# Sample convolution on GpSimd, running tap sums in PSUM, a projection in four banks, and other banks for the first two expert blocks

## The edit

- GpSimd computes the convolution of the samples for all four groups (products, then a tree of adds); DVE keeps only the prompt's taps, all 31 in each group, and its two running sums lie in PSUM banks 6 and 7. TensorE's nine taps are gone.
- The projection uses banks 0 to 3 only, half by half: each half waits for the evacuation of the same half of the chunk before.
- ScalarE takes the root of each tile of x by itself, and DVE makes each tile's diagonal as it comes; the loads of the small vectors are issued by ScalarE's queue.
- Three pool halves run ahead of the layer norm's transposes, one behind them and one behind the transposes back (before: four ahead, one behind).
- Block 0 has its x in `h_hi`/`h_lo`, block 1 accumulates in banks 0 to 3, so the transposes for block 1 run inside block 0; block 2's x goes through banks 6 and 7.
- The last down product goes to banks 4 and 5, and its input is split into two halves, ahead of the evacuation of the block before on ScalarE.

```diff
+            def convolve_samples(q):
+                g.wait_ge(s_glu, q + 1)
+                if q:
+                    g.wait_ge(s_pg, 13 * q)
+                ws = cwT[:, q:q + 1, :].to_broadcast([P, NB, TAPS])
+                for t in range(NT):
+                    g.tensor_tensor(taps_s[:, :, t, :], glu_s[:, q, :, t:t + TAPS], ws, ALU.mult).then_inc(s_pg, 1)
+                g.wait_ge(s_pg, 13 * q + 8)
+                flat = taps_s.rearrange("p b t k -> p (b t) k")
+                g.tensor_tensor(flat[:, :, 0:15], flat[:, :, 0:15], flat[:, :, 16:31], ALU.add).then_inc(s_pg, 1)
+                g.wait_ge(s_pg, 13 * q + 9)
+                for i, w in enumerate((8, 4, 2)):
+                    g.tensor_tensor(flat[:, :, 0:w], flat[:, :, 0:w], flat[:, :, w:2 * w], ALU.add).then_inc(s_pg, 1)
+                    g.wait_ge(s_pg, 13 * q + 10 + i)
+                g.tensor_tensor(sum_s[:], flat[:, :, 0], flat[:, :, 1], ALU.add).then_inc(s_pg, 1)
+                g.wait_ge(s_pg, 13 * q + 13)
+                g.tensor_scalar(conv[:, q, SEQ:T], sum_s[:], convb[:, q:q + 1], None, ALU.add).then_inc(s_convs, 1)
+
+            g.wait_ge(s_small, 5)
+            convolve_samples(0)
+            g.wait_ge(s_ev, 2 + G)
+            newest_rows(0, u_s, PB)
+            for q in range(1, G):
+                convolve_samples(q)
+            newest_rows(1, glu_s, CB)
...
+            act.activation(out=ss[:, 1, :], in_=ss[:, 0, :], func=ACT.Sqrt).then_inc(s_ss, 1)
+            act.wait_ge(s_ss, 1)
             for j in range(J):
+                r = rows[j]
                 act.wait_ge(s_x[j], 16)
-                act.activation(out=junk[j % 2][0:rows[j], :], in_=h[0:rows[j], j, :], func=ACT.Square,
-                               accum_out=ss[0:rows[j], 0, j:j + 1]).then_inc(s_ss, 1)
-                act.wait_ge(s_ss, j + 1)
-            act.activation(out=ss[:, 1, :], in_=ss[:, 0, :], func=ACT.Sqrt, scale=1.0 / D, bias=eps[:]).then_inc(s_ss, 1)
+                act.activation(out=junk[j % 2][0:r, :], in_=h[0:r, j, :], func=ACT.Square,
+                               accum_out=ss[0:r, 0, j:j + 1]).then_inc(s_ss, 1)
+                act.wait_ge(s_ss, 2 * j + 2)
+                act.activation(out=ss[0:r, 1, j:j + 1], in_=ss[0:r, 0, j:j + 1], func=ACT.Sqrt, scale=1.0 / D,
+                               bias=eps[0:r, :]).then_inc(s_ss, 1)
...
+                for a in range(2):
+                    act.wait_ge(s_proj, 2 * q + a + 1)
+                    if kind == "pool":
                         g_ = 2 * n + a
-                        last = evacuate(b + 2 * a, u_p[:, g_, PB:], u_s[:, g_, :, PB:])
-                        last.then_inc(s_u, 1)
-                else:
-                    act.activation(out=conv[:, n, :].rearrange("p (a t) -> p a t", a=2), in_=ps[:, b + 2:b + 4, 0:HT], func=ACT.Sigmoid)
-                    evacuate(b, glu_p[:, n, CB:], glu_s[:, n, :, CB:]).then_inc(s_val, 1)
+                        evacuate(2 * a, u_p[:, g_, PB:], u_s[:, g_, :, PB:]).then_inc(s_ev, 1)
+                    elif a == 0:
+                        evacuate(0, glu_p[:, n, CB:], glu_s[:, n, :, CB:]).then_inc(s_ev, 1)
+                    else:
+                        act.activation(out=conv[:, n, :].rearrange("p (a t) -> p a t", a=2), in_=ps[:, 2:4, 0:HT], func=ACT.Sigmoid).then_inc(s_ev, 1)
...
+            half_out(0)
+            half_out(1)
+            tail(2, 0, CB, conv_prompt[0, 0])
+            tail(3, 1, NS, conv_sample[0, :, CB - NT:, :])
+            half_out(2)
+            act.wait_ge(s_var, J)
+            act.activation(out=lnr[:, 0, :], in_=mv[:, :, 1], func=ACT.Sqrt, bias=eps[:]).then_inc(s_std, 1)
+            half_out(3)
+            for j in range(J - 1):
+                silus(j)
+            half_out(4)
+            silus(J - 1)
             def high(c0, it):
...
+            act.wait_ge(s_thd, 2 * nit + 2)
+            for half in range(2):
+                ks = slice(HALF * half, HALF * half + HALF)
+                act.activation(out=h_hi[:, ks, :].rearrange("p k t -> p (k t)"), in_=ps[:, half, :], func=ACT.Copy,
+                               scale=1.0 / ALPHA).then_inc(s_end_hi, 1)
             result(0, nit)
-            h_high(1, nit)
             high(dn_chunk(1, last=True) + DN_CHUNKS - 1, nit)
...
+            def scale_of(j):
+                dve.wait_ge(s_ss, 2 * j + 3)
+                link(dve.reciprocal(ss[:, 2, j:j + 1], ss[:, 1, j:j + 1]))
                 dve.tensor_scalar(diag[:, j, :], ident[:], ss[:, 2, j:j + 1], None, ALU.mult).then_inc(s_xr, 1)
...
+            sums = ps[:, 6, :], ps[:, 7, :]
...
-                for t in range(taps):
+                for t in range(TAPS):
                     w = cwT[:, bass.ds(q, 1), t:t + 1].rearrange("p a t -> p (a t)")
                     src_p = glu_p[:, bass.ds(q, 1), t:t + SEQ].rearrange("p a t -> p (a t)")
 
                     if t == 0:
-                        dve.tensor_scalar(acc_p, src_p, w, cb, ALU.mult, ALU.add).then_inc(s_convp, 1)
+                        dve.tensor_scalar(sums[0], src_p, w, cb, ALU.mult, ALU.add).then_inc(s_convp, 1)
                     elif t == 1:
-                        dve.tensor_scalar(odd_p, src_p, w, None, ALU.mult).then_inc(s_convp, 1)
+                        dve.tensor_scalar(sums[1], src_p, w, None, ALU.mult).then_inc(s_convp, 1)
                     else:
-                        if t == NT + 1:
-                            dve.wait_ge(s_convs, 3 * q + 1)
                         dve.wait_ge(s_convp, (TAPS + 1) * q + t - 1)
-                        acc = odd_p if t % 2 else acc_p
-                        dve.scalar_tensor_tensor(out=acc, in0=src_p, scalar=w, in1=acc, op0=ALU.mult, op1=ALU.add).then_inc(s_convp, 1)
-
-                    if t < NT:
-                        ws = cwT[:, bass.ds(q, 1), :].to_broadcast([P, NB, TAPS])
-                        src_s = glu_s[:, bass.ds(q, 1), :, t:t + TAPS].rearrange("p a b k -> p (a b) k")
-                        last = dve.tensor_tensor(taps_s[:, :, t, :], src_s, ws, ALU.mult)
-                        if t == NT - 1:
-                            last.then_inc(s_convs, 1)
-                    elif t == NT + 1:
-                        dve.tensor_reduce(sum_s[:], taps_s.rearrange("p b t k -> p (b t) k"), AX.X, ALU.add).then_inc(s_convs, 1)
-                    elif t == NT + 3:
-                        dve.wait_ge(s_convs, 3 * q + 2)
-                        dve.tensor_scalar(acc_s, sum_s[:], cb, None, ALU.add).then_inc(s_convs, 1)
-                dve.wait_ge(s_convp, (TAPS + 1) * q + taps)
-                dve.tensor_tensor(acc_p, acc_p, odd_p, ALU.add).then_inc(s_convp, 1)
-                if taps < TAPS:
-                    dve.wait_ge(s_convp, (TAPS + 1) * q + taps + 1)
-                    dve.wait_ge(s_taps, 1)
-                    dve.tensor_tensor(acc_p, acc_p, ps[:, 2, :], ALU.add).then_inc(s_convp, 1)
+                        dve.scalar_tensor_tensor(out=acc_p if t == TAPS - 1 else sums[t % 2], in0=src_p, scalar=w, in1=sums[t % 2], op0=ALU.mult, op1=ALU.add).then_inc(s_convp, 1)
+
+                dve.wait_ge(s_convp, (TAPS + 1) * q + TAPS)
+                dve.tensor_tensor(acc_p, acc_p, sums[1], ALU.add).then_inc(s_convp, 1)
...
+            x_low(0, 0, dst=h_lo, hi=h_hi)
             slots()
             tables()
             slot_tables()
-            step(0, 0)
-            step(1, 0)
+            tokens(2, 0)
+            for c in range(PARTS, GU_CHUNKS):
+                low_part(c, 0)
+            x_low(1, 0)
+            select(1, 0)
+            for c in range(GU_CHUNKS, GU_CHUNKS + AHEAD):
+                low_part(c, 0)
+            swiglu(0, 0)
+            places(0, 0)
+            tokens(3, 0)
+            for k in range(AHEAD, GU_CHUNKS):
+                low_part(gu_chunk(1) + k, 0)
+                if k == GU_CHUNKS // 2 - 1:
+                    h_low(0, 0, src=psh0)
+            for m in range(DN_CHUNKS - 1):
+                low_part(dn_chunk(0) + m, 0)
+            dve.wait_ge(s_used, gu_chunk(1) + GU_CHUNKS)
+            clamp_up(src=psd)
+            clamp_gate(src=pst)
+            low_part(dn_chunk(0) + DN_CHUNKS - 1, 0)
+            hidden(1, 0)
+            x_low(2, 0, src=psx2)
+            select(2, 0)
+            places(1, 0)
...
-                b = 4 * (q % 2)
-                if q == 1:
-                    pe.wait_ge(s_small, 5)
-                if q in (2, 4, 5):
-                    pe.wait_ge(s_val, q // 2)
-                elif q == 3:
-                    pe.wait_ge(s_u, 2)
-                if q == 4:
-                    pe.wait_ge(s_u, 4)
                 for a in range(2):
+                    if q:
+                        pe.wait_ge(s_ev, 2 * (q - 1) + a + 1)
                     w = ring[:, q % PARTS, a * K * P:(a + 1) * K * P].rearrange("p (k n) -> p k n", k=K)
                     for k in range(K):
                         for n in range(2):
```

(172 more changed lines are left out.)

70 lines of the change are left out of this document (26 added, 44 removed).

## The computation

```python
xn = rmsnorm(x, g_mix)
proj = xn @ w_in                       # 512 pool channels, 2 x 512 GLU channels
y_pool = ((window means of u) - u) @ pool_w[g] * pool_scale     # windows 2, 4, 8, 16
glu = a * sigmoid(gate)
d = causal depthwise conv(glu, 31 taps) + conv_b                # 4 groups of 128 channels
y_conv = silu(layernorm(d))
h = x + concat(y_pool, y_conv) @ w_out
hn = rmsnorm(h); logits = hn @ w_router + b_router              # top 4 of 32 experts
# per block of 128 rows of one expert:
hdn = (clip(up) + 1) * g * sigmoid(1.702 * g);  y = hdn @ w_down[e] + b_down[e]
out = rmsnorm(h + gated sum of the four choices)
```

## Baseline

| | us |
|---|---|
| median of three runs (1457.34 to 1459.01) | 1458.86 |
| the profiled execution | 1460.4 |
| its span | 1458.3 |
| PE busy / DVE busy / ACT busy / POOL busy in the span | 1386.1 / 1264.3 / 919.1 / 196.7 |
| start of the projection (L1085) on the chain | 30.32 |
| start of DVE's second convolution / third / fourth (L713) | 94.04 / 121.02 / 147.82 |
| start of the layer norm's transposes (L1152) on the chain | 172.53 |
| one pool half (L1112) after them on the chain | 7.03 |
| start of the first conv half (L1112) on the chain | 185.96 |

### Profiler output for the unedited kernel

The page is one execution under the profiler, slowest core; times in us unless marked ns, Lnnn a source line. Parts: engine busy times, 40 slices in busy tenths (PEclk is TensorE's granted clock), DMA queues, the critical chain, the costliest instruction groups (busy, mean ns, idle before and its releaser), DMA issues.

```text
span 1458.3 us, 18364 instructions
## 1 busy us (share of the span) xinstructions
PE 1386.1 (95%) x6254; PEld 1107.5 (76%) x6254; DVE 1264.3 (87%) x1014; ACT 919.1 (63%) x659; POOL 196.7 (13%) x98
## 2 busy tenths in 40 slices
PE   5999997899999999999999999999999999999964
PEld 5775454688888888888888888888888888888851
DVE  2789858799999999999999999999999999999947
ACT  3002153577777777777777777777777777777732
POOL 1000000101111111111111111111111111111100
PEclk9999997899999999999999999999999999999987
DMA  9303014879999999999998999999999999999818
GB/s 303 112 0 120 6 51 184 348 292 371 370 365 373 368 369 373 366 361 371 374 376 356 376 364 369 359 375 366 365 367 371 365 363 375 366 368 371 333 44 311
DMA packets 100783, 452.73 MB, mean 310 GB/s; under 512 B 13114, under 2 KB 25946, under 8 KB 66763
## 3 DMA queue, kind: packets, MB, share of 16 engines
q1 hardware_dynamic: 89120, 426.39, 74.8%
q0 software_dynamic: 9776, 19.70, 3.6%
q10 hardware_dynamic: 1867, 6.38, 1.2%
HBM read 446.30 MB, written 22.33 MB: 321 GB/s over the span
## 4 chain that ended last, share of the span: by engine, by line
PE 92%; DVE 3%; issue 2%; DMA 2%; ACT 1%; SPq 0%; DVEq 0%; POOLq 0%; ACTq 0%
PE ps L1269 70%; PE ps L1085 6%; PE ps L1112 5%; PE ps L1279 2%; PE ps L1254 2%; PE ps L1262 2%; PE ps L1298 1%; PE ps L1052 1%; DMA h<-in_x_sample_dram 1%; DVE w_lo L795 1%; DMA ring<-choice_rows_dram 1%; PE ps L1141 1%; DVE h L1015 1%; PE ps L1184 0%; PE ps L1340 0%
## 5 line engine op out<-in xcount | busy, mean ns | idle before, releaser
L795 DVE TENSOR_TENSOR w_lo<-ring,w_hi 128x2048 fp32r<-128x2048 f32 x192 | 435.5, 2289 | 41.5 <-ACT w_hi L534 40.1
L795 DVE TENSOR_TENSOR w_lo<-ring_more,w_hi 128x2048 fp32r<-128x2048 f32 x192 | 435.1, 2289 | 40.4 <-ACT w_hi L534 39.0
L534 ACT ACTIVATE w_hi<-ring_more 128x2048 fp32r<-128x2048 f32 x192 | 364.4, 1915 | 111.0 <-PE ps L1269 111.0
L534 ACT ACTIVATE w_hi<-ring 128x2048 fp32r<-128x2048 f32 x192 | 364.9, 1916 | 106.4 <-PE ps L1269 106.3
L1269 PE MATMUL ps<-w_hi,x_hi 128*128 128x512 f32 x1024 | 276.0, 392 | 2.9 <-DVE x_lo L948 2.4
L1269 PE MATMUL ps<-w_hi,x_lo 128*128 128x512 f32 x1024 | 274.6, 390 | 0.0
L1269 PE MATMUL ps<-w_lo,x_hi 128*128 128x512 f32 x1024 | 274.6, 390 | 0.0
L1269 PEld LDWEIGHTS ps<-w_hi,x_hi 128*128 128x128 f32 x1024 | 193.2, 189 | 44.2 <-DVE x_lo L948 2.8
L1269 PEld LDWEIGHTS ps<-w_lo,x_hi 128*128 128x128 f32 x1024 | 192.8, 188 | 40.3
L1269 PEld LDWEIGHTS ps<-w_hi,x_lo 128*128 128x128 f32 x1024 | 192.8, 188 | 40.2
L440 POOL DMA_INDIRECT choice_rows_dram<-y_sb,row_cur x32 | 90.0, 2814 | 939.0 <-issue 873.0
(11 more groups left out here) (227 smaller groups left out, 990.4 us busy)
## 6 DMA issues: line engine op xcount, KB each, us to landing
ring<-in_w_gate_up_dram SPq DMA_DIRECT2D x128, 1024.0 KB, 7.9
ring_more<-in_w_gate_up_dram SPq DMA_DIRECT2D x128, 1024.0 KB, 7.9
ring<-in_w_down_dram SPq DMA_DIRECT2D x64, 1024.0 KB, 6.6
ring_more<-in_w_down_dram SPq DMA_DIRECT2D x64, 1024.0 KB, 6.2
ring<-in_w_in_dram SPq DMA_DIRECT2D x12, 512.0 KB, 6.8
wout<-in_w_out_dram SPq DMA_DIRECT2D x1, 4096.0 KB, 15.8
ring<-choice_rows_dram SPq DMA_DIRECT2D x4, 1024.0 KB, 13.0
ring_more<-choice_rows_dram SPq DMA_DIRECT2D x4, 1024.0 KB, 15.8
```

What stands on the lines that cost most here:

```text
L534: act.activation(out=w_hi[:, c0 % PARTS, :], in_=raw(c0), func=ACT.Copy).then_inc(s_hi, 1)
L795: dve.tensor_tensor(w_lo[:, c0 % PARTS, :], raw(c0), w_hi[:, c0 % PARTS, :].bitcast(F32), ALU.subtract).then_inc(s_lo, 1)
```

## Expected

The projection's start, DVE's convolutions and short TensorE waits at the first two blocks and the last set the end. Net about 13.5 us before the blocks, plus 5 and 2.5, gives 21; with 2 allowed, 1440 us, range 1431 to 1453.

## Timing with the edit

The kernel now needs 1.4% less time.

The changed kernel takes 1438.25 us (median of four, 1438.11 to 1438.53) against 1458.93 us of the kernel before (the three runs above and a fourth), a ratio of 0.9859 (95% interval 0.9842 to 0.9876), so 20.7 us or 1.4% less. The profiled execution took 1438.18 us; its span is 1435.6 us.

A forecast was written before the change was run, and what follows sets the result against it.

The forecast's parts named there:

- the layer norm's transposes: With start and convolutions together, the transposes ahead of the layer norm come 20 us earlier, near 152.5.
- given back behind them: Behind the layer norm's transposes one more pool half of 7.03 us, partly hidden, gives back 6.5 us.
- the first two blocks: TensorE's wait of about 6 us between block 1's x transposes and its bias: 5 us counted as saved.
- the last product: The last down product waits 3.93 us for the split of its input; halves save about 2.5 us.
- an allowance of 2: 2 us allowed for DVE's taps being slowed by GpSimd's traffic or by PSUM.
- The start: Matmuls on x begin tile by tile: projection 6.5 us earlier than 30.32, each evacuation DVE waits for about 1 us.
- The convolutions: DVE's convolutions after the first lose about 4.9 us each, three times 14.7, less about 2 for nine returning taps.
- The feared way to a slower kernel: GpSimd takes 30 us or more a group, delaying the layer norm: about 1466 us; chance of slower 0.04.

## Review

### Why the prediction was right in its sum, and not in every step

The prediction said 1440 us and the kernel takes 1438.25. The main cause of the outcome is that GpSimd takes the samples' convolution from DVE while DVE's running sums stay in PSUM, so that both engines run at full rate: with the sums alone put back to SBUF the kernel took 1457.83 us against 1459.82 of the kernel before on the same chip, a gain of 2.0 in place of 20.7 us, and with the samples put back on DVE and the sums left in PSUM it took 1454.53 us, a gain of 5.3. Smaller parts add to it: undoing the roots by tiles costs 5.2 us, undoing the first and last blocks' banks 9.1.

That the total came within 2 us is in part luck, as misses of opposite sign cancel: by the two traces the layer norm's transposes came 2.1 us later than forecast and 0.9 was lost in the routing, which the forecast left out; against that 0.4 less was given back behind them, the first two blocks gave 1.4 and the last product 1.8 more, and an allowance of 2 was not needed.

- The start was to give 6.5 us at the projection and 1 more at the evacuation; the projection begins 6.8 us earlier and DVE's second convolution 7.5. Right, and for the projection shown: with one root for all tiles it was back at 30.05 us. The 0.7 us more at the convolution are read from the traces; no run put the projection's order in half chunks back alone.
- The convolutions were to lose 4.9 us each; they lose 4.5 (26.98 to 22.48). With the two sums of a group now started in PSUM, their first instructions take 0.81 and 0.75 us (before 0.55 and 0.48), which is the missing 0.4 and a little more. It goes with the place and not with GpSimd: with the samples on DVE the first instruction takes 0.81 us into PSUM and 0.55 into SBUF.
- The layer norm's transposes were forecast at 152.5 and begin at 154.62. DVE's three groups, done at 153.84, explain 1.3 of that; the rest is a chain the sum had not counted: TensorE waited 6.01 us, until 143.93, for GpSimd's copy of the newest rows behind its last group, then ran one pool half, and ScalarE's evacuation of it ended at 154.5. The wait in TensorE's timeline after the change:

```profile
143.93 1.06 PE L1154 MATMUL ps<-ident,xT 128*64 128x128 f32 x4 [6.01 <-POOL xT L441]
```

- Behind the transposes 6.5 us were to be given back; it was 6.1 (13.43 to 19.49), and putting that pool half ahead again brought the distance to 13.40 and the kernel to 1432.90 us.
- The first two blocks were to give 5 us, DVE being nearly full; they gave 6.4. What made it possible is an idle time that the forecast did not look at: before, DVE sat 7.80 us in block 1 until ScalarE's `h_hi`; after the change DVE's rows in block 1 follow on each other, and the chain there is DVE's `w_lo`, 15.50 us in one piece. The clock has a part in it too: over the stretch from block 0's first product to block 2 the same 303 matmuls kept TensorE busy for 63.76 us at a granted clock of 0.97 of 2.4 GHz, before for 66.31 at 0.91 (means of stretches at its two levels, 1.2 and 2.4 GHz), which is 2.6 of the 6.4 us; TensorE's idle time fell by the other 3.8, a wait of 6.08 us ahead of block 1's bias among it. DVE's wait in its timeline before:

```profile
294.24 1.23 DVE L953 SCALAR_TENSOR_TENSOR h_lo<-ps,h_hi 128x1024 fp32r<-128x1024 f32 x1 [7.80 <-ACT h_hi L586]
```

- The last product was to give 2.5 and gave about 4.3: the bias matmul goes ahead, and the split is halved and stands ahead of the evacuation. In proportion this was the step most off. From the last transposes to the first product it was 4.95 us (1396.48 to 1401.43) and is 1.50 (1379.13 to 1380.63), 3.45 less; most of the rest is the clock, which the sum had no term for: before, TensorE had sat idle for 3.93 us, and over the next 4 us (from 1400.41) the granted clock was 0.62, most of that at the lower level; after the change it is 1.00 over the first 4 us of products.
- The 2 us allowed for taps slowed by GpSimd or by PSUM were not needed: after the change 84 taps, in half of whose time GpSimd works, average 749 ns, and before 750. But the forecast took the place of the sums for a detail of that size. It was worth 18.7 us: the sum came out because the change had put them where no price is paid. No term of it depends on that place, so for sums in SBUF it would have read 1440 us as well, where 1457.83 was measured; here the forecast was lucky.
- The feared way to a slower kernel, GpSimd at 30 us or more a group, did not come: 11.2 us with sums in PSUM, and 15.8 from its first product to its last add with sums in SBUF (87.50 to 103.34).

The groups of taps that carry this, from the list of groups of instructions on DVE between 86 and 165 us (busy us, mean ns; idle before), after the change:

```profile
L778 DVE SCALAR_TENSOR_TENSOR ps<-glu_p,cwT,ps 128x512 f32<-128x512 f32 x84 | 55.6, 749 | 0.0
```

before it, with both inputs in SBUF and GpSimd at rest:

```profile
L730 DVE SCALAR_TENSOR_TENSOR shared<-glu_p,cwT,shared x30 | 22.5, 750 | 0.0
```

in the changed kernel with the sums put back to SBUF and the samples on GpSimd:

```profile
L779 DVE SCALAR_TENSOR_TENSOR shared<-glu_p,cwT,shared x39 | 40.5, 1039 | 0.0
L779 DVE SCALAR_TENSOR_TENSOR win_p<-glu_p,cwT,win_p 128x512 f32<-128x512 f32 x36 | 34.5, 958 | 0.0
```

and with the sums in SBUF and the samples back on DVE:

```profile
L760 DVE SCALAR_TENSOR_TENSOR shared<-glu_p,cwT,shared x44 | 32.8, 744 | 0.0
L760 DVE SCALAR_TENSOR_TENSOR win_p<-glu_p,cwT,win_p 128x512 f32<-128x512 f32 x41 | 30.5, 745 | 0.0
```

The same instruction takes 744 to 750 ns with both inputs in SBUF and GpSimd at rest, about 1000 on average in a stretch in which GpSimd works part of the time, and 749 with one input in PSUM beside GpSimd (753 with the samples back on DVE, so with GpSimd at rest). The Trainium skill's page "SBUF — State Buffer", section "Who interferes with whom", says that a DVE instruction with two SBUF inputs contends with a GpSimd instruction that reads SBUF, and that one with at most one SBUF input, outside the two-port modes, does not. The traces agree on both: 1039 and 958 ns with two SBUF inputs, 749 with one.

### What to carry to other kernels

Before work is moved from DVE to GpSimd, look at what DVE runs meanwhile: here the move gained 15.4 us where each tap read one operand from SBUF and one from PSUM, and lost 5.3 where it read both from SBUF. When the order on an in-order engine is rearranged, count what lands behind the last wait: one pool half of 7 us moved behind the layer norm gave back 6 us, and could have stayed ahead. Look for idle time on the engine that would set the pace next (7.80 us on DVE in block 1) before discounting a saving there.

### What the runs showed of the hardware that was not expected

DVE and GpSimd slow each other, both at once, and by an amount that depends on GpSimd's instruction: a DVE tap with two SBUF inputs starts every 0.66 us with GpSimd at rest, every 1.09 us beside GpSimd's 248-element products, and one took 2.74 us beside a 960-element add. The products slow down in step: beside those taps they start every 1.09 us too (at 89.80, 90.89 and 91.98), and every 5.16 / 8 = 0.65 beside taps with sums in PSUM. The same page of the Trainium skill, in its section "SBUF: two separate sides", says that whichever of the two starts first holds the pair of SBUF ports that they share for the whole instruction and the other waits fully. The traces agree in kind, not in size: a tap of 0.66 us and a product of 0.65 that excluded each other wholly would start every 1.31 us; measured was 1.09, so by the times that the profile shows they overlapped in part.

A running sum in PSUM costs DVE nothing per tap here: 28 taps in 18.52 us, 0.66 each, as in SBUF with GpSimd at rest. Only the first instruction of each of the two sums is longer, 0.81 and 0.75 us in place of 0.55 and 0.48.
